# Three products of constants in front of the narrow levels of the second mixer's recurrence

## What was changed

Ahead of each narrow level, from the third of the first head on, TensorE multiplies a 128 by 128 matrix of ones by itself three times, into the columns 0 to 127 of the bank that the level is about to fill. This stands behind the wait for the bank (`hg_take`) and ahead of the wait for the level's inputs (`hg_mul`, or `hg_f` for level 7). Nothing reads the three results; the level writes over what it uses. That is 46 times three products.

```diff
+        def pe_busy(out, n):
+
+            for _ in range(n):
+                nc.tensor.matmul(out, C("ones"), C("ones")[:, 0:out.shape[1]], start=True, stop=True)
+
         def pe_level(hd, l):
             n = (NL - DIRECT) * hd + l - DIRECT
             if l >= DIRECT and n >= 2:
                 nc.tensor.wait_ge(sg("hg_take"), n - 1)
             if l == 0 and hd >= 2:
                 nc.tensor.wait_ge(sg("hs_m0"), hd - 1)
+            if l >= DIRECT and n >= 2:
+                pe_busy(ps[:, n % 2, 0:P], 3)
             if l == HLEVELS:
                 nc.tensor.wait_ge(sg("hg_f"), hd + 1)
                 mm = pe_near(hd, l, kkall[hd], proj[:, 8 + hd, :])
             else:
                 nc.tensor.wait_ge(sg("hg_mul"), HLEVELS * hd + l + 1)
```

## The computation

```python
cb = jnp.cumsum(ff, axis=-2)                       # ff: log of the forget gate
diff = cb[..., :, None, :] - cb[..., None, :, :]
dec = jnp.exp(jnp.where(incl, diff, -jnp.inf))     # incl: lower triangle
attn = jnp.sum(qq[..., :, None, :] * dec * kk[..., None, :, :], axis=-1)
o = einsum('bhtd,bhde->bhte', qq * jnp.exp(cb), S) + einsum('bhts,bhse->bhte', attn, vv)
S = S * jnp.exp(cl[..., 0, :])[..., None] + einsum('bhsd,bhse->bhde', kk * jnp.exp(cl - cb), vv)
```

## Where the time went without the edit

| | |
|---|---|
| median of 3 runs (lowest to highest) | 1804.72 us (1803.48 to 1810.65) |
| the profiled execution: own time, span | 1804.26 us, 1802.5 us |
| TensorE busy | 1677.8 us, 93% of the span |
| VectorE, ScalarE, POOL busy | 65%, 42%, 26% |
| chain that ended last: TensorE, VectorE, issue, ScalarE | 77%, 13%, 4%, 3% |

### Its profile

One profiled execution on the slowest core, in us unless ns is written; L12 is line 12 of the kernel. 1 busy time (PEld: TensorE's weight loads), 2 busy tenths in 40 slices (PEclk: granted clock), 3 DMA queues, 4 the chain that ended last, 5 costly groups with the idle time before them and its releaser, 6 DMA issues.

```text
span 1802.5 us, 34126 instructions
## 1 busy us (share of the span) xinstructions
PE 1677.8 (93%) x13982; PEld 1574.1 (87%) x13982; DVE 1166.0 (65%) x2000; ACT 760.4 (42%) x1405; POOL 461.4 (26%) x443
## 2 busy tenths in 40 slices
PE   6899987989899999999999999778899999999997
PEld 6888854878799999999999998666679999999997
DVE  6599948674646858595872322377664785858586
ACT  5234525433434434253451224577653443435352
POOL 1135300063021314041250000376512221405033
PEclk9999979887999999999999999877689999999998
DMA  7111220100222222222232222111122222222221
GB/s 213 38 67 60 101 71 1 48 3 1 77 83 83 82 84 88 87 83 94 71 101 71 83 82 72 59 51 62 51 72 83 83 94 71 87 90 82 86 80 66
DMA packets 37803, 133.27 MB, mean 74 GB/s; under 512 B 4880, under 2 KB 7904, under 8 KB 37264
## 3 DMA queue, kind: packets, MB, share of 16 engines
q1 hardware_dynamic: 35984, 122.11, 20.7%
q0 software_dynamic: 1088, 6.25, 1.0%
q10 hardware_dynamic: 576, 2.73, 0.4%
HBM read 119.90 MB, written 10.84 MB: 73 GB/s over the span
## 4 chain that ended last, share of the span: by engine, by line
PE 77%; DVE 13%; issue 4%; ACT 3%; DMA 1%; SPq 1%; POOL 1%; DVEq 0%; ACTq 0%; POOLq 0%
PE ps L462 38%; PE ps L644 18%; PE ps L2072 3%; PE ps L451 3%; DMA ring<-in_w 1%; PE ps L2528 1%; DVE arena L1634 1%; DVE best L1636 1%; PE ps L2577 1%; PE ps L1217 1%; DVE wsp L438 1%; PE ps L1240 1%; PE ps L1237 1%; DVE arena L1006 1%; PE ps L1296 1%
## 5 line engine op out<-in xcount | busy, mean ns | idle before, releaser
L462 PE MATMUL ps<-x_hi,wsp 128*128 128x296 f32 x3840 | 696.5, 302 | 21.7 <-DVE wsp L438 15.8
L462 PEld LDWEIGHTS ps<-x_hi,wsp 128*128 128x128 f32 x3840 | 579.9, 190 | 30.1 <-DVE wsp L438 21.5
L462 PE MATMUL ps<-x_lo,wsp 128*128 128x296 f32 x1920 | 419.3, 300 | 0.0
L434 ACT ACTIVATE wsp<-ring 128x1024 fp32r<-128x1024 f32 x136 | 144.0, 1059 | 528.6 <-PE ps L462 475.0
L462 PEld LDWEIGHTS ps<-x_lo,wsp 128*128 128x128 f32 x1920 | 314.7, 190 | 0.0
L438 DVE TENSOR_TENSOR wsp<-ring,wsp 128x1024 fp32r<-128x1024 f32 x136 | 172.5, 1269 | 77.7 <-ACT wsp L434 76.8
L644 PE MATMUL ps<-hid,wst 128*128 128x296 f32 x1536 | 217.9, 300 | 2.1 <-issue 1.4
L644 PEld LDWEIGHTS ps<-hid,wst 128*128 128x128 f32 x1536 | 212.5, 188 | 4.0 <-issue 4.0
L875 POOL TENSOR_TENSOR cst<-ring 128x512 f32<-128x512 f32 x32 | 47.6, 1488 | 560.4 <-issue 516.5
L644 PE MATMUL ps<-hid,wsp 128*128 128x296 f32 x1152 | 163.4, 300 | 2.7 <-issue 2.7
L644 PEld LDWEIGHTS ps<-hid,wsp 128*128 128x128 f32 x1152 | 159.1, 188 | 4.4 <-DVE wsp L718 4.4
(11 more groups left out here) (394 smaller groups left out, 2760.7 us busy)
## 6 DMA issues: line engine op xcount, KB each, us to landing
ring<-in_w SPq DMA_DIRECT2D x200, 512.0 KB, 3.3
arena<-in_shgrn SPq DMA_DIRECT2D x8, 512.0 KB, 3.5
out_hgrn_s<-arena SPq DMA_DIRECT2D x8, 512.0 KB, 2.9
arena<-in_kvpages SPq DMA_DIRECT2D x16, 192.0 KB, 2.6
h<-in_x SPq DMA_DIRECT2D x4, 592.0 KB, 8.7
out_y<-xn SPq DMA_DIRECT2D x4, 592.0 KB, 3.4
arena<-in_sdelta POOLq DMA_DIRECT2D x1, 2048.0 KB, 7.8
out_delta_s<-arena POOLq DMA_DIRECT2D x1, 2048.0 KB, 7.4
```

The source lines that it names most:

```text
L434: nc.scalar.activation(wsp[:, j % 2, 0, :], ring[:, j % SLOTS, :], ACT.Copy).then_inc(w_hi, 1)
L462: mm = nc.tensor.matmul(ps[:, 2 * (j % 2) + e, 0:HALF], a[:, k * P:(k + 1) * P], b[:, k, e * HALF:(e + 1) * HALF], start=(k == order[0] an ...
```

## A guess before measuring

The prediction saw TensorE busy 139 of 173 us in the recurrence, about 100 us at half speed. Gain of 2.9 us less 1.9 us cost gave 1.0 us in nearly 8 heads, 8 us: 1797 us, range 1780 to 1821.

## Timing with the edit

New time over old: 1.0058, so slower.

With the products the kernel takes 1816.85 us (median of 9 runs, 1812.50 to 1823.46) against 1809.13 us before (9 runs beside them). The ratio is 1.0058, 95% interval 1.0043 to 1.0074: slower, by 10.5 us after the ratio and 7.7 us after the medians. The profiled execution took 1823.46 us (span 1821.6 us), the slowest of the nine, so its times per head are read for the mechanism and the medians for the size.

The account below looks back on a forecast made before the run.

Parts of the forecast that it names:

- 1.9 us of cost in each head: In the recurrence, the part of the added products' time that lands on the path: about 1.9 us a head.
- 2.9 us of gain by the clock: At lines 2535 and 2528, full speed for the first and for half of the second saves about 2.9 us a head.
- The price of a group: Three added 128x128 products on TensorE: 0.4 us at full or 0.8 us at half clock, 18 to 36 us in all.
- What hides: Level 2's group falls into a 1.76 us gap; 4 and 5 mostly run during VectorE's adds; 3, 6, 7 push later products.
- The clock: In each head, groups of levels 3 to 5 beside line 2528 bring full clock back some 3 to 6 us earlier.
- the slow stretch: Ten microseconds in each head at lowered TensorE clock, holding lines 2528 and 2535; its start was expected to remain.
- The rival named: Clock does not react; groups lengthen TensorE's chain by 1.9 us or more a head, about 1820 us; slower by over 0.5%: 0.30.

## Looking back

### Why the prediction was wrong

The prediction was 1797 us, faster; measured were 1816.85 us, slower by 0.58% (0.43 to 0.74%). It set 1.9 us of cost in each head against 2.9 us of gain by the clock. The cost was too low, and most of the gain did not come where it was expected.

The main cause of the loss is the time of the products on TensorE's own chain. In the profiles a head takes 23.49 us in place of 20.91. Of that, 0.93 us lie ahead of the state products (line 2528 of the kernel before), where the group of level 3 stands. Another 1.82 us lie between the state products and the output products (line 2592). There the chain used to go through VectorE, for 6.2 us in one head; with the groups of levels 4 to 7 added, TensorE's own work takes 7.9 us and ends last. With the groups ahead of levels 2, 6 and 7 alone the kernel took 1799.82 us, 0.28% less than before; the groups ahead of levels 3, 4 and 5 on top of those cost 0.86% (1.0058 - 0.9972), 15.5 us, and turn the gain into the loss.

- **The price of a group: wrong by a factor of nearly two.** The prediction took the line of the chunk sums (line 2535 of the kernel before) as eight products of 0.13 us at full and 0.26 us at half clock, and so 0.4 or 0.8 us for a group. Those were eight records of four products. In the trace after, a group of three is six records and takes 0.67 to 0.87 us of the chain at full clock and 1.28 to 1.58 us at half. The source shows four products a head at that line, so the count could have been seen. The Trainium skill, "FP8 and Floating Point Precision", section "TensorE Precision Notes", says that true FP32 takes four passes through the array. From that, an estimate is 4 x 128 columns at 2.4 GHz, 0.21 us a product or 0.64 us a group; the trace agrees, with 0.67 us.
- **What hides: right for level 2, and for levels 4 and 5 only while they were alone.** The prediction let the groups of levels 4 and 5 run while VectorE adds the sample states. TensorE itself idled only 0.16 us in that wait. The stretch between the state products and the chunk sums grew from 1.37 to 3.75 us a head. With the groups of levels 3, 4 and 5 alone it grew to 3.42 us, but up to the output products only 0.62 us of that was left, and in one head the chain still ran through VectorE. With the groups of levels 2, 6 and 7 alone, the stretch up to the output products grew by 0.90 us; with all of them it grew by 1.82 us, since they share the same 6 us of the chain through VectorE. Judging each group by itself was the mistake. Level 2's group did fall into its wait: that stretch took 5.39 us before and 5.38 us after. The group of level 3, which was expected to push what follows, lengthened its stretch by 0.93 us.
- **The clock: the direction right, the size wrong.** The prediction had the slow stretch shortened by 3 to 6 us and 2.9 us a head saved, by the chunk sums (1.0 us) and, with about as much again, by half of the state products. These two make 2.0 us and not 2.9, so that by its own terms hardly anything was left over 1.9 us of cost. The clock did gain: the time at half clock (2 x (1 - mean granted clock) x span) fell from 213 to 185 us over the whole kernel, and with products of 8 columns, which hold TensorE nearly as long, it was 285 us and the kernel took 1850.45 us. Between those two kernels 100 us at half clock go with 34 us of time; by that, the 28 us gained are worth about 10 us, an estimate, where the forecast had 2.9 us in nearly 8 heads, 23 us. The state products kept their 3.62 us. The chunk sums became 0.7 us shorter a head, and little of that was a gain, since before the change the chain behind the state products ran through VectorE and not through them. In four of five heads the slow stretch still took ten microseconds; products that had been added filled a part of it.
- **The rival named.** That the clock does not react and the groups simply lengthen TensorE's chain, 1820 us: its time was close and its lengthened chain was right, but its condition was not met. With products of 8 columns, where the clock even fell, the loss is four times as large (1.0245).

The Trainium skill, "TensorE: Matmul & The Clock Gate", section "What's actually happening", says that the throttled clock is the default and that activity releases it. The runs agree as far as wide products go (mean clock 0.76 in a stretch of 173 us, 0.71 without them); with products of 8 columns it was 0.60, though the profile has TensorE busy 160 us there and 155 us with the wide ones.

Not settled: at which lines the groups of levels 2, 6 and 7 alone gain their 0.28%. The time at half clock fell from 213 to 180 us, but the single profiles of before and of that kernel vary by about as much as the gain, and in the second to the sixth head the two are alike (20.91 and 21.04 us). That the clock is the source of this gain is likely and not shown by itself. Level 2's group was not run without those of 6 and 7, nor level 3's without those of 4 and 5.

### What to carry to other kernels

Work added to raise TensorE's clock paid here only in part of the places: the half that stood mostly at TensorE's waits gave 0.28%, and all of it cost 0.58%. Put such work in front of waits that the timeline shows as idle, price it from records counted against the source, and add up all that is to hide behind one stretch of another engine before calling any of it hidden. Two sets of such products can buy the same clock (180 and 188 us at half clock alone, 185 us together, 213 us without), so measure each alone before adding both. When a faster clock is to save time on a line, look first whether the chain of waits goes through that line.

### What the runs showed of the hardware

A float32 product of 8 columns holds TensorE nearly as long as one of 128 columns in this row of products (six records in 1.3 to 1.45 us against 1.47 to 1.65 us, both at half clock), yet its effect on the granted clock was the opposite: 285 us at half clock over the kernel against 185 us, and 213 us without any such products. And time at half clock is not lost at half its length here: the 100 us between narrow and wide products went with 34 us of the kernel's time, and in the 29 runs of the unchanged kernel each us at half clock went with 0.39 us. In the profile a float32 product of this kernel is two records (276 for the 138 added products).
